# Packed small inputs, long rows for x and values, moved rotation tables and outgoing values, and a stepwise mLSTM norm in a two-layer trunk on eight cores

## What was changed

The small inputs are packed on the host into five tensors (pack0, pack1, pack2, pack3, packb), each read by one DMA. x is laid out so that a half of it is one long row in each partition, read by two DMAs a half. o_gv and o_sv are written as the partitions have them, 1024 values in one row, and put in order on the host. The tables cs0 and the outputs kout0 and vout0 change places in the arena; cs1 goes to weight slot 3, loaded by GpSimd at the first mLSTM step. Two weight loads of the mixer go to other slots and later steps. The waits for the stores of attention group 0 move from the qs step to the n step, those for group 1 from the first Hyena projection to the F step. In mLSTM's norm, GpSimd squares, VectorE adds up in an own step (ms), and the two products of `my` become one operation for each head; the sum of both directions becomes one operation for each head as well.

```diff
-        d["xT"] = inp("xT", [D, T])
-        d["cvec"] = inp("cvec", [128, 8])
+        d["xT"] = inp("xT", [2, 128, 4096])
+        d["pack0"] = inp("pack0", [128, 208])
+        d["pack1"] = inp("pack1", [128, 908])
+        d["pack2"] = inp("pack2", [33, 1664])
+        d["pack3"] = inp("pack3", [128, 1268])
+        d["packb"] = inp("packb", [128, 1296])
         d["w_ada"] = inp("w_ada", [NL, 18, 128, 4096])
...
-        self.xT = sb("xT", [128, 8, T])
+        self.xT = sb("xT", [128, 2, 8, 512])
...
+        self.pack3, self.packb = sb("pack3", [128, 1268]), sb("packb", [128, 1296], BF16)
+        p3 = self.pack3
...
-        at(8192, (a, "cs0", [128, 2, T], F32))
+        at(8192, (a, "kout0", [128, T], F32), (a, "vout0", [128, 8, 128], F32))
         at(8192, (m, "hf", [128, 8, 256], F32))
         at(m0 - 8192, (a, "t10", [128, 2, 512], F32), (a, "tb0", [128, 2, 512], F32))
-        at(qs0, (a, "kout0", [128, T], F32), (a, "vout0", [128, 8, 128], F32))
+        at(qs0, (a, "cs0", [128, 2, T], F32))
...
+        a["cs1"] = self.slots[3].bitcast(F32).rearrange("p (a b) -> p a b", a=2)
...
-    def load(self, key, src, where=None):
+    def load(self, key, src, where=None, f32=False):
...
-        sl = self.slots[i][:, 0:src.shape[1]]
+        sl = self.slots[i].bitcast(F32) if f32 else self.slots[i][:, 0:src.shape[1]]
...
+                self.after(self.POOL, ("sp_xy4", "x"), ("sp_xy5", "x"))
             if s == 2 and g == 3:
                 self.POOL.wait_ge(*self.upto("dve_yh", (l, 1, 1)))
             if (l, s, g) == (0, 0, 4):
-                for to, nm in ((self.ident_bf, "ident"), (self.blockones, "blockones"), (self.mc, "mc"), (self.smask, "swamask")):
...
+                POOL.dma(self.packb[:], d["packb"]).then_inc(*self.landed("pool_packb", 0))
             self.load_gu(l, s, g, main if s == 2 and g < 3 else None)
...
+                ml.append(("ms", i, 0))
                 ml.append(("my", i, 0))
...
-            elif kind == "my":
+            elif kind == "ms":
                 ACT.wait_ge(*self.upto("dve_ss", (l, x)))
...
-                    self.after(ACT, ("dve_pre", (l, 11)), ("sp_out_k", (l, 1)), ("sp_out_v", (l, 1)))
+                    self.after(ACT, ("dve_pre", (l, 11)))
...
+                if x == 0:
+                    self.after(ACT, ("sp_out_k", (l, 1)), ("sp_out_v", (l, 1)))
...
                 if n % 8 == 0:
-                    self.after(DVE, ("sp_out_k", (l, 0)), ("sp_out_v", (l, 0)), ("act_kf", (l, 0, 1)))
...
-                    DVE.wait_ge(*self.upto("dve_hn0", (l, x, i - 1)))
+                    DVE.wait_ge(*self.upto("dve_hn", (l, x, i - 1)))
+                else:
+
+                    self.after(DVE, ("sp_out_k", (l, 0)), ("sp_out_v", (l, 0)), ("act_kf", (l, 0, 1)))
...
                 if i < 4:
                     DVE.tt(hv, nv[:, :, 0:64], rb, ALU.mult).then_inc(*self.done("dve_hn", (l, x, i)))
-                    self.alias["dve_hn0", (l, x, i)] = ("dve_hn", (l, x, i))
...
                 else:
-                    tmp = R4(m["sq1"][:, x, :])
-                    if i > 4:
-                        DVE.wait_ge(*self.upto("dve_ss", (l, i - 1)))
-                        DVE.wait_ge(*self.upto("dve_hn1", (l, x, i - 1)))
-                    else:
-                        DVE.wait_ge(*self.upto("dve_P", l))
-                    DVE.tt(tmp, nv[:, :, 0:64], rb, ALU.mult).then_inc(*self.done("dve_hn", (l, x, i)))
-                    self.alias["dve_hn0", (l, x, i)] = ("dve_hn", (l, x, i))
-                    self.after(DVE, ("dve_hn", (l, x, i)), ("dve_hn", (l, 1 - x, 7 - i)))
-                    DVE.tt(hv, hv, tmp, ALU.add).then_inc(*self.done("dve_hn1", (l, x, i)))
-            elif kind == "my":
-
-                for q, t in enumerate((x, 7 - x)):
-                    DVE.wait_ge(*self.upto("dve_hn1", (l, q, x)))
-                    DVE.tt(m["sq1"][:, q, :], m["hf"][:, t, :], m["hf"][:, t, :], ALU.mult).then_inc(*self.done("dve_sq1", (l, x, q)))
+                    DVE.wait_ge(*self.upto("dve_hn", (l, 1 - x, 7 - i)))
+                    for hh in range(4):
+                        y = DVE.stt(hv[:, hh, :], nv[:, hh, 0:64], rd[:, hh:hh + 1], hv[:, hh, :], ALU.mult, ALU.add)
+                    y.then_inc(*self.done("dve_hn", (l, x, i)))
+            elif kind == "ms":
+
                 if x > 4:
-                    DVE.wait_ge(*self.upto("dve_hm", (l, x - 1, 1)))
+                    DVE.wait_ge(*self.upto("dve_ya", (l, x - 1)))
                 for q in range(2):
-                    DVE.wait_ge(*self.upto("dve_sq1", (l, x, q)))
+                    DVE.wait_ge(*self.upto("pool_sq", (l, x, q)))
                     y = DVE.red(m["ssn"][:, q, :], R4(m["sq1"][:, q, :]), ALU.add)
                 y.then_inc(*self.done("dve_ss", (l, x)))
-                DVE.wait_ge(*self.upto("act_ss", (l, x)))
+            elif kind == "my":
+                self.after(DVE, ("act_ss", (l, x)), ("dve_hn", (l, 0, x)), ("dve_hn", (l, 1, x)), ("pool_go", (l, 7)))
                 for q, t in enumerate((x, 7 - x)):
-                    hv = R4(m["hf"][:, t, :])
-                    DVE.tt(hv, hv, m["ssn"][:, q, :].unsqueeze(2).to_broadcast([128, 4, 64]), ALU.mult).then_inc(*self.done("dve_hm", (l, x, q)))
-                for q, t in enumerate((x, 7 - x)):
-                    self.after(DVE, ("dve_hm", (l, x, q)), ("pool_go", (l, t)))
-                    DVE.tt(m["sgo"][:, t, :], m["hf"][:, t, :], m["sgo"][:, t, :], ALU.mult).then_inc(*self.done("dve_ya", (l, t)))
+                    for hh in range(4):
+                        hc = slice(hh * 64, hh * 64 + 64)
+                        y = DVE.stt(m["sgo"][:, t, hc], m["hf"][:, t, hc], m["ssn"][:, q, hh:hh + 1], m["sgo"][:, t, hc], ALU.mult, ALU.mult)
+                y.then_inc(*self.done("dve_ya", (l, x)))
...
-                self.after(DVE, ("pe_rot", (l, n)), ("sp_cs", (l, x)))
+                self.after(DVE, ("pe_rot", (l, n)), ("slot3_in", ("cs", l)) if x else ("sp_cs", l))
...
 
+        def keys(x, i):
+
+            t = self.ORDER[x][i]
+            if i >= 2:
+                POOL.wait_ge(*self.upto("pe_u2", (l, x, i - 2)))
+            self.after(POOL, ("act_ktok", (l, t)), ("act_wk", l))
+            POOL.tt(R4(self.kw[:, i % 2, x, :]), R4(m["ktok"][:, t, :]), m["wkall"][:, t, x * 4:x * 4 + 4].unsqueeze(2).to_broadcast([128, 4, 64]), ALU.mult
+                    ).then_inc(*self.done("pool_kw", (l, x, i)))
...
-                self.after(POOL, ("act_raw", (l, n)), ("sp_cs", (l, x)))
+                self.after(POOL, ("act_raw", (l, n)), ("slot3_in", ("cs", l)) if x else ("sp_cs", l))
...
-            elif kind == "w":
-
+            elif kind == "w" and i == 0:
+                if x == 0:
+                    self.load(("cs", l), d["ropeCS"], (3,), f32=True)
+                    self.after(POOL, ("pe_rot", (l, 5)), ("pool_t1", (l, 5)))
+                keys(x, 0)
+                if x == 1:
+                    self.load(("D1", l), d["w_in"][l, 4], (0,))
+                    for j in jobs[0:2]:
+                        self.load_mod(j, (2, 1))
+                    if not jobs:
+                        self.load(("D2", l), d["w_inD"][l], (1,))
+            elif kind == "u" and i < 7:
+                keys(x, i + 1)
+                if x and 1 <= i < len(jobs):
+                    if i + 1 < len(jobs):
+                        self.load_mod(jobs[i + 1], (2, 1))
+                    else:
+                        self.load(("D2", l), d["w_inD"][l], (1,))
+            elif kind == "n" and i >= 4:
                 t = self.ORDER[x][i]
-                if i >= 2:
-                    POOL.wait_ge(*self.upto("pe_u2", (l, x, i - 2)))
-                elif i == 0:
-                    self.after(POOL, ("pe_rot", (l, 5)), ("pool_t1", (l, 5)))
-                self.after(POOL, ("act_ktok", (l, t)), ("act_wk", l))
-                POOL.tt(R4(self.kw[:, i % 2, x, :]), R4(m["ktok"][:, t, :]), m["wkall"][:, t, x * 4:x * 4 + 4].unsqueeze(2).to_broadcast([128, 4, 64]), ALU.mult
-                        ).then_inc(*self.done("pool_kw", (l, x, i)))
-                if (x, i) == (1, 0):
-                    self.load(("D1", l), d["w_in"][l, 4], (0,))
-                    self.load(("D2", l), d["w_inD"][l], (1,))
-                    for j in jobs[0:2]:
-                        self.load_mod(j, (2, 3))
-                if x and 2 <= i + 1 < len(jobs):
-                    self.load_mod(jobs[i + 1], (2, 3))
+                if i > 4:
+                    POOL.wait_ge(*self.upto("dve_ss", (l, i - 1)))
+                else:
+                    POOL.wait_ge(*self.upto("dve_P", l))
+                POOL.wait_ge(*self.upto("dve_hn", (l, x, i)))
+                POOL.tt(m["sq1"][:, x, :], m["hf"][:, t, :], m["hf"][:, t, :], ALU.mult).then_inc(*self.done("pool_sq", (l, i, x)))
             elif kind == "hu" and (x, i) == (0, 1):
                 for q in range(3):
...
         SP.wait_ge(*self.upto("pe_d", (l, 0, 7, 1)))
```

(88 more changed lines are left out.)

39 lines of the change are left out of this document (14 added, 25 removed), and 2 rows, old and new, of the table CHAIN.

## The program it belongs to

```python
def swiglu(h, wg, wu, wd):
    return (jax.nn.silu(h @ wg) * (h @ wu)) @ wd

def hyena_filter(L, p):               # a small network: 33 features -> 64 -> 64 -> 256, times a window
    ...
def mlstm_bidir(q, k, v, o, ig, fg, state_f, state_b, p):
    ...
    hs = (h_f + rev(h_b)).transpose(0, 2, 1, 3)
    hs = hs * lax.rsqrt(jnp.mean(hs * hs, -1, keepdims=True) + EPS)
    y = hs.reshape(b, L, GROUP_W) * p['g_mlstm'].astype(F32) * jax.nn.sigmoid(o.astype(F32))
    return y.astype(q.dtype), st_f, st_b

def mix_latent(h, cache, p):          # mix_context: the same without cache and rotary, and it returns keys, values and states
    ...
    ya, _, _ = mlstm_bidir(aq, ak, av, ao, ai, af, st_f, st_b, p)
    qB = rope_2d(rmsnorm(_heads(bq, H_B), p['g_qnorm']), row, col)
    kB = rope_2d(rmsnorm(_heads(bk, KV_B), p['g_knorm']), row, col)
    ...
    yb = attend_blocks(qB, ..., None)     # global attention
    ...
    yc = swa_banded(qC, kC, vC, ..., _sink(p['sinks']))   # window attention
    yd = hyena_mixer(du, p)
    return jnp.concatenate([ya, yb, yc, yd], -1) @ p['w_out'], None

def trunk_layer(x, mod, p, mixer):
    def part(i):
        return mod[:, i][:, None, :]
    h = rmsnorm(x, p['g_ff1']) * (1 + part(1)) + part(0)
    x = x + 0.5 * part(2) * swiglu(h, p['w1_gate'], p['w1_up'], p['w1_down'])
    h = rmsnorm(x, p['g_mix']) * (1 + part(4)) + part(3)
    y, ctx_state = mixer(h)
    x = x + part(5) * y
    h = rmsnorm(x, p['g_ff2']) * (1 + part(7)) + part(6)
    x = x + 0.5 * part(8) * swiglu(h, p['w2_gate'], p['w2_up'], p['w2_down'])
    return x, ctx_state
```

## Baseline

| what | before |
|---|---|
| time, median of 3 runs | 1855.77 us (1803.46 to 2047.77) |
| the profiled execution, its time | 1804.73 us |
| its span, slowest of 8 cores | 1803.7 us (cores 1790.2 to 1803.7) |
| granted TensorE clock, mean of a core | 0.942 to 0.950 |
| TensorE busy | 1542.9 us (86%) |
| VectorE busy | 624.7 us (35%) |
| ScalarE busy | 592.2 us (33%) |
| GpSimd busy | 173.4 us (10%) |
| share of TensorE in the chain that ended last | 76% |
| share of DMA in it | 6% |

### Profiler output for the unedited kernel

The page is one execution under the profiler, slowest core; times in us unless marked ns, Lnnn a source line. Parts: engine busy times, 40 slices in busy tenths (PEclk is TensorE's granted clock), DMA queues, the critical chain, the costliest instruction groups (busy, mean ns, idle before and its releaser), DMA issues.

```text
span 1803.7 us, 26600 instructions; the slowest of 8 cores (1790.2 to 1803.7 us)
## 1 busy us (share of the span) xinstructions
PE 1542.9 (86%) x9496; PEld 765.3 (42%) x9496; DVE 624.7 (35%) x1290; ACT 592.2 (33%) x1077; POOL 173.4 (10%) x266
## 2 busy tenths in 40 slices
PE   0879999994666889999999999999566579999997
PEld 0234444452443444444444444445343344444443
DVE  0332121334575644221114121134566354511113
ACT  0251111353554443311115111155564343511114
POOL 1000000213011101000000000022111101000000
PEclk9999999997788999999999999999687799999999
DMA  9855842615222456996167774240202415952022
GB/s 155 187 94 94 144 77 49 119 21 99 57 55 49 97 94 120 171 166 126 29 105 146 132 141 82 46 95 1 59 10 49 94 36 102 176 94 49 1 49 94
DMA packets 38778, 160.74 MB, mean 89 GB/s; under 512 B 5423, under 2 KB 14040, under 8 KB 25338
## 3 DMA queue, kind: packets, MB, share of 16 engines
q0 software_dynamic: 23808, 139.61, 44.5%
q1 hardware_dynamic: 14842, 19.42, 3.6%
HBM read 289.16 MB, written 9.45 MB: 166 GB/s over the span
## 4 chain that ended last, share of the span: by engine, by line
PE 76%; DVE 6%; DMA 6%; ACT 6%; issue 5%; SPq 0%; DVEq 0%; ACTq 0%; POOL 0%; POOLq 0%
PE ps L71 76%; ACT sb_arena L77 3%; DMA sb_arena<-hwin 2%; DMA o_gv<-sb_arena 2%; DVE sb_arena L80 2%; DVE sb_Clo L90 1%; DVE sb_arena L90 1%; DMA o_sv<-sb_arena 1%; ACT sb_hT L77 1%; ACT sb_rstd L77 1%; DMA sb_arena<-ropeCS 1%; ACT sb_sqb L77 1%; DVE sb_arena L93 0%; ACT sb_f32s L77 0%; ACT L77 0%
## 5 line engine op out<-in xcount | busy, mean ns | idle before, releaser
L71 PE MATMUL ps<-sb_hT,sb_slot 128*128 128x512 bf16 x2432 | 545.7, 383 | 20.7 <-ACT sb_hT L77 14.2
L71 PE MATMUL ps<-sb_arena 128*128 128x512 bf16 (+5 forms) x2424 | 403.8, 312 | 128.0 <-ACT sb_arena L77 76.5
L77 ACT ACTIVATE sb_arena<-ps 128x512 bf16<-128x512 f32 (+6 forms) x556 | 289.2, 545 | 582.9 <-PE ps L71 579.6
L71 PEld LDWEIGHTS ps<-sb_hT,sb_slot 128*128 128x128 bf16 x2432 | 235.6, 99 | 304.1 <-issue 38.1
L71 PEld LDWEIGHTS ps<-sb_arena 128*128 128x128 bf16 (+1 forms) x2424 | 201.0, 104 | 329.1 <-issue 178.4
L80 DVE TENSOR_TENSOR sb_arena<-sb_arena,ps 128x512 bf16<-128x512 f32 (+1 forms) x208 | 126.1, 606 | 475.2 <-PE ps L71 469.9
L71 PE MATMUL ps<-sb_hT,sb_arena 128*128 128x512 bf16 x1088 | 237.1, 379 | 0.0
L77 ACT ACTIVATE sb_sqb<-sb_xT 128x512 bf16<-128x512 f32 x112 | 68.8, 625 | 330.5 <-DVE sb_xT L90 306.7
L90 DVE SCALAR_TENSOR_TENSOR sb_xT<-ps,sb_Gcoef,sb_xT 128x512 f32<-128x512 f32 x96 | 72.1, 751 | 277.2 <-PE ps L71 277.2
L71 PEld LDWEIGHTS ps<-sb_hT,sb_arena 128*128 128x128 bf16 x1088 | 105.6, 98 | 126.1 <-issue 0.3
L71 PE MATMUL ps<-sb_arena,sb_slot 128*128 128x512 bf16 x608 | 138.6, 379 | 3.8 <-DVE sb_arena L80 3.8
(11 more groups left out here) (113 smaller groups left out, 892.5 us busy)
## 6 DMA issues: line engine op xcount, KB each, us to landing
sb_slot<-w_gu POOLq DMA_DIRECT2D x27, 1024.0 KB, 15.6
sb_slot<-w_ada POOLq DMA_DIRECT2D x25, 1024.0 KB, 11.4
sb_arena<-w_gu POOLq DMA_DIRECT2D x17, 1024.0 KB, 19.1
sb_arena<-w_down POOLq DMA_DIRECT2D x24, 704.0 KB, 7.3
sb_arena<-w_ada POOLq DMA_DIRECT2D x11, 1024.0 KB, 13.6
sb_slot<-w_in POOLq DMA_DIRECT2D x10, 1024.0 KB, 16.6
sb_slot<-dftF POOLq DMA_DIRECT2D x6, 1024.0 KB, 15.7
sb_slot<-dftG POOLq DMA_DIRECT2D x8, 768.0 KB, 7.5
```

What stands on the lines that cost most here:

```text
L71: return BLANK if self.e is None else self.e.matmul(out, lhsT=lhsT, rhs=rhs, start=start, stop=stop)
L77: return BLANK if self.e is None else self.e.activation(out=out, in_=in_, func=func, bias=bias, scale=scale)
```

## Timing with the edit

Run time went down by 4.7%.

| | before | after |
|---|---|---|
| time, median | 1830.32 us (1803.46 to 2047.77, 4 runs) | 1720.44 us (1719.57 to 1777.3, 4 runs) |
| ratio, with its 95% interval | | 0.9534 (0.9507 to 0.9562) |
| the profiled execution, its time | 1804.73 us | 1721.06 us |
| its span, slowest of 8 cores | 1803.7 us | 1720.0 us |
| TensorE busy | 1542.9 us (86%) | 1530.5 us (89%) |

The kernel became 4.7% faster. The median of before is pulled up by two disturbed runs; the ratio leaves such runs out, and the profiled executions, 1804.73 and 1721.06 us, are undisturbed ones, 83.7 us apart. The engines did nearly the same work, so the gain is waiting that went away.

The account below looks back on a forecast made before the run. TensorE was taken to set the end nearly everywhere, except where it waits for transfers. Gains of 28 + 25 + 10 + 9 + 15 = 87 us, less 11 us, from 1804.7 us gave 1728 us, range 1695 to 1772 us.

Parts of the forecast that it names:

- The start: Kernel start: 1,091 short rows become 289 longer ones, hwin lands about 11 us after issue, not 40; gain 28 us.
- The next limit that was feared: Kernel start: with the filter inputs landing early, the weights and x become the next limit; 28 us counted.
- The stores: Mixer, o_gv and o_sv: longer rows and moved places gain 25, 10 and 15 of 27.0, 12.1 and 18.9 us.
- The tables: Mixer, rotation tables: the second tables are loaded long before use, gaining 9 of 10.4 us.
- The norm: mLSTM norm: squares move to GpSimd, VectorE gets more but smaller operations; 0, with 4 us either way.
- The 11 us taken off for waits that come next: Slot 3 is held by the tables, so DFT matrices and second Hyena weights come later; 11 us off the gain.
- The strongest way to the other side: Start gains only 8 us, VectorE's split operations bound mLSTM, late Hyena weights cost the stores' gain; ends at 1790 us.

## Afterwards

### Why the prediction came out as it did

**The outcome.** 1728 us was forecast and 1720.4 us measured, inside the range of 1695 to 1772 us. The main cause is that the chain of waits lost its transfers. The largest single part is the start: the filter inputs, the small tensors without which TensorE can't begin, landed after 15.6 us in place of 47.9 us, TensorE's first matmul moved from 48.18 to 15.87 us, and the packs with the long rows of x alone, in the kernel before, gave 32.8 us. The rest came in the mixer, where the waits for three stores, of 27.0, 12.1 and 18.9 us, gave 23.1, 8.3 and 13.8 us, and a wait for the rotation tables, of 10.4 us and on one core only, gave up to 7.6 us. That the forecast came within 8 us is in part luck, as its errors cancelled.

**The start, forecast as 28 us: right direction, sized too small, the cause half named.** The forecast let the landing go by the number of rows, from 40 us after the issue to 11 us, and counted 28 us. The last pack of filter inputs, which holds what hwin (the last of them before) held, landed 13.7 us after its issue, 26.5 us less than before; the 5.8 us that were left out are those by which it is issued earlier (1.95 in place of 7.77 us), since eight issues ahead of it are gone. The number of rows does order the landings. With pack1, that last pack, in four short rows for each long one, the landing moved from 15.6 to 33.2 us, so that three kernels give a series: 289 rows in 15.6 us, 673 in 33.2 us, 1,091 in 47.9 us. The next limit that was feared, the weights and x, did not show: from 16 to 60 us TensorE works on the filters, and x and the weights arrive under that. Why a row costs so much was shown by one added wait. With the weights held back until the filter inputs had landed, the kernel before had all its short rows at 9.04 us and its first matmul at 13.16 us, and took 1769.35 us, as fast as with the packs. So the price is not the row but the weights beside it. An estimate says how: the 384 rows added to pack1 are 24 for each of 16 engines, and cost 17.6 us, 0.73 us a row, where a weight packet takes 0.69 us (62.4% of 16 engines' 60 us over 864 packets). So each row seems to have waited for one weight packet. The Trainium skill ("DMA: Bandwidth & Descriptors", Queues, rings and completion order) says that a DMA engine goes round the queues that have work, a packet at a time, with 9 to 17 descriptors typical in a packet. The 0.73 us agrees with the turns, but fits one row a turn, not nine: the 384 added rows are also 384 added packets in the profile.

**The stores, forecast as 25, 10 and 15 us and measured as 23.1, 8.3 and 13.8 us: close sums, one wrong reason.** The forecast took o_gk, 512 KB in 4 KB rows in 3.5 us, as the measure of what o_gv would take once its rows were as long. This is the step that failed. o_gv in long rows took 11.1 and 12.8 us: weights for the steps behind it are loaded just then, and o_gk had the engines for itself. What counts is this company: in layer 0 the store o_sv, nearly clear of weights, took 3.3 us in 512-byte rows and 3.1 us in long ones, and in layer 1, beside the loads of the DFT matrices, 18.9 and 13.3 us. With the long rows alone in the kernel before, the waits of 27.0 and 18.9 us only fell to 12.2 and 12.6 us and the kernel gained 21 us. What removes the rest are the moved places and waits. For o_gv they let VectorE write the scaled queries at once and ask for the store's end some 17 us later; for o_sv the place stayed and only the wait moved, to a later Hyena step. With them, even stores in 512-byte rows left only 7.7 us of waiting and the kernel at 1725.9 us. So the long rows are worth 21 us with the old places and waits and about 5 us or less with the new ones, and the two halves are not to be added up.

**The tables, forecast as 9 us: 7.6 us on one core in layer 0, none in layer 1.** This term rested on a wait that is not a property of the kernel. In layer 0 the tables took 10.4 us on the slowest core of before, beside the second group's context loads, and were waited for. On its seven other cores the same stretch was 5 to 6 us shorter, and with the weights held at the start, where the tables kept their old place, no core showed the long one. (In layer 1 another core of before had the tables in its chain, for 8.4 us.) The next slowest core of before ended 4.2 us earlier, so the moved tables are worth at most about that in this execution; they were not tried by themselves. In layer 1 the two slowest cores are as far apart before that place (68.0 us) as after it (68.3 us).

**The norm, forecast as 0 with 4 us either way: held, near its edge.** With the old norm in the kernel after the time was 1723.79 us, 3.4 us more, and the stage took 80.7 us against 80.4 us in layer 0. More but smaller operations did not cost: VectorE had 27 more in that stage and was busy 1.3 us less. Of the 3.4 us, 2.4 us lie behind the stage, from the store o_sv of layer 1 to the first output, where every core took 355.9 us with the old norm and 353.5 us with the new one; TensorE's granted clock was a little lower there with the old norm (0.91 against 0.96 over 40 us). That the clock is the cause is not shown. The forecast had no such path.

**The 11 us taken off for waits that come next: wrong.** The forecast expected the DFT matrices and the second Hyena weights to be late, as weight slot 3 holds the tables. They were not: from the first Hyena activation of layer 1 to the first output the kernel after even gained 2.2 us, and no transfer but the packs is in its chain. Without these 11 us the sum is 87 us, and 1718 us (with them it is 1728.7 us, given as 1728). It comes close to the 83.7 us measured because the start was sized 4 to 5 us too small and the other terms 6 us too large (59 us forecast, 52.8 us from one landmark of the two traces to the next).

**The strongest way to the other side, 1790 us,** rested on a start that gains 8 us, on VectorE's split operations and on late Hyena weights. None of the three happened: 32.8 us, 0 us and 0 us.

### What to carry to other kernels

A small input that many engines wait for should not share the DMA engines with a stream of weights while it is in flight: give it few rows, or start the stream behind it, which here was one line and worth the same 33 us. A store in the chain of waits is first a question of who needs its place and when; move the place or the reader, and the row length hardly matters (here about 5 us or less, against 21 us). Before a wait is entered in a sum, look whether the other cores have it too: the 10.4 us for the tables in layer 0 stood on one core of eight. Before a transfer is priced from another one of the same bytes, look at what else ran in the engines during that one.

### What the runs showed of the hardware

- Two stores of the same bytes and rows, o_gk and o_gv, took 3.0 and 12.0 us in the same kernel. One and the same store, o_sv in 512-byte rows, took 3.3 us in layer 0 and 18.9 us in layer 1 of the kernel before. The difference is the weights in flight.
- The DMA share hardly tells the difference between a good start and a bad one: 0.93 with TensorE idle and 0.95 with TensorE busy. What counts is whose rows come first.
- TensorE's clock after a short stop differs from core to core in one execution. In the first feed-forward TensorE stood still on every core for 3.3 to 3.4 us for ScalarE, until 102.2 to 104.5 us in the kernel after. From 104 to 108 us that kernel was granted 1.00 on cores 1, 3 and 4 and 0.50 on cores 2 and 7, that is 1.2 GHz of 2.4. The kernel before, behind the same stop (136 to 140 us), was granted 1.00 on cores 0, 6 and 7 and 0.50 on core 2. Windows of core 2 of the kernel after show the fall and the return (length; busy of PE, PEld, DVE, ACT, POOL; granted clock, DMA share, GB/s):

```profile
104.00:108.00 4.00, 3.55 (x9) 1.35 (x10) 0.69 (x1) 0.78 (x2) 0.00 (x0) 0.50 0.86 164
108.00:112.00 4.00, 4.00 (x15) 1.54 (x13) 0.69 (x1) 0.60 (x1) 0.00 (x0) 0.73 0.03 6
112.00:116.00 4.00, 4.00 (x20) 1.86 (x19) 0.69 (x1) 0.60 (x1) 0.53 (x1) 1.00 0.00 0
```

  So landmarks of two traces from different cores can be off by 3 us without any cause in the change.
